# New step orders on five queues in the first stage of a hybrid DeltaNet and attention layer, with part of an inversion on VectorE

## The chip, the cores and the metric

The kernel runs on the eight cores of one Trainium2 chip. Every core executes the same program on its own data, and the cores exchange nothing. The metric is device time in microseconds of the slowest core. An engine runs its own instructions in the order in which they were issued; engines meet only at semaphores.

## The reference, cut to what matters

One encoder layer for a prompt of 2048 rows of width 1024 (16 learned rows are put ahead of it) and a sample of 32 rows. All rows are normalised and multiplied with one projection. From it come keys, values and queries of a gated DeltaNet of 8 heads (after a short causal convolution and SiLU), its gates, and the operands of a sliding-window attention; both outputs go through an output projection, two layer norms and an MLP. What matters here is the DeltaNet's recurrence, evaluated in chunks:

```
qkv = silu(conv4(h @ w_in[:, :CONV_CH]))         # k and q normalised per head
A = strict_lower(beta * (k @ k.T) * decay)       # per head and chunk
T = I + A
W, U = solve(T, beta * exp(G) * k), solve(T, beta * v)
u = U - W @ S
S = exp(G_end) * S + k_decayed.T @ u             # to the next chunk
```

The state S makes the chunks sequential, and every chunk needs the inverse of a unit lower triangular matrix.

## The kernel before, in words

Each core owns 256 rows of the prompt and 4 of the sample. The state at its first row depends on all rows before it, so each core runs the recurrence over its whole prefix, in 18 tiles of up to 128 rows: tile 0 holds the 16 learned rows, tiles 1 to 16 the prompt, tile 17 (SAMPLE) the sample. A core with a shorter prefix has zero rows at the front, so all cores do the same work.

Three stages follow one another, each a program of its own: `keys_stage` (L217, keys, values, gates, the recurrence and the core's own queries), `own_stage` (L1696, outputs and attention), `mlp_stage` (L2426). Between stages all semaphores of the stage are set to zero by `clear_semaphores` (L157): 112 after the first stage, 62 and 21 after the next two, 13 at the end. Each is one instruction, dealt out to four engines.

The first stage is a software pipeline of 18 periods (0 to 17) and 4 own periods (18 to 21). A period computes three projections ("products": one slot of 128 output columns for a block of three tiles, 384 columns wide, 272 in the first block and 288 in the last). A block has nine: one of gates, eight of keys and values. A product is 24 matmuls in one of two PSUM banks, so product g can begin only when ScalarE has evacuated g − 2. In TensorE's `period` (L914) each product is cut into three fills, so nine fills, 0 to 8, and between them stand the small matmuls of the recurrence. In period p the gates are of tile p − 2, the front (keys' products, decayed keys) of p − 3, the values of p − 4, the state of p − 5; the tile being turned is p + 3, the one being normalised p + 4.

One tile's way through the queues is this. TensorE multiplies keys with keys (`key_products`, L806). ScalarE takes the keys' norms (`key_norms`, L1531). VectorE makes strengths and decayed keys (`strengths` L1101, `decayed_keys` L1118), which raises `at_done`. ScalarE then issues four DMAs that write them to a buffer in DRAM (`to_lanes`, L1550), and SyncE loads them back (`load_lanes`, L615) with one matrix in one partition ("lane"), 128 lanes. GpSimd inverts there 32 by 32 blocks, column by column, 31 steps of a multiply and an add, each depending on the one before (`inverses`, L1675). SyncE stores and reloads the result (L625, L634). TensorE joins the blocks (`pair_rows` L817, `pair_update` L829, `from_state` L839, `solve_head` L849, `carry_over` L856, `solve_rest` L863) with VectorE and ScalarE between (`copy_pair_rows` L1149, `place_pair` L1156 and L1490, `residue` L1163, `take_over` L1174, `update` L1179), and `state_update` (L870) with `new_state` (L1187) gives the state for the next tile. The sample tile's steps are done by VectorE in period 21 (`last_inverses`, L1198).

The convolutions bind the same queues by another way. ScalarE's `evacuate_conv` (L1405) copies a product from its bank and writes the first tap into `row`; VectorE adds three taps (`convolve`, L1059); ScalarE applies SiLU to the whole period's rows a period later (`silus`, L1470), with a table load before and after; SyncE stores them (`store_rows`, L572). There is one `row` buffer, so in `evacuate_conv` the write, which also releases the bank, waits for the store of the rows before it:

```
if batch:
    act.wait_ge(s["row_out"], rows_stored(ROWS[batch - 1]))
last = act.activation(out[:, 0:w], bank[:, 0:w], ACT.Copy, scale=tap)
last.then_inc(s["evacuated"], 1)
```

`load_lanes` waits too, until the four DMAs of `to_lanes` have landed:

```
sp.wait_ge(s["at_out"], by(t, 16 * BLOCKS32))
```

At the end of the stage SyncE stores the convolutions' tails (L711), waits for that store, then stores the two states (L714, L716).

Of the kernel before, what the change touches and what calls it, by code (L numbers as in the profile page):

```python
# [23 lines left out]
P = 128  # L24
# [48 lines left out]
SAMPLE, LAST_STEPS = TILES - 1, 2 * (SMALL - 1)  # L73
# [83 lines left out]
def clear_semaphores(nc, sems):  # L157

    with nc.Block() as block:
        @block.sync  # L160
        def _(sp):
            for sem in sems[0::4]:
                sp.sem_clear(sem)

        @block.scalar
        def _(act):
            for sem in sems[1::4]:
                act.sem_clear(sem)

        @block.vector  # L170
        def _(dve):
            for sem in sems[2::4]:
                dve.sem_clear(sem)

        @block.tensor
        def _(pe):
            for sem in sems[3::4]:
                pe.sem_clear(sem)
# [38 lines left out]
def keys_stage(nc, ctx, io, stored, state, e_cum, kept):  # L217
# [43 lines left out]
    lane_t = m.sb("lane_t", [P, 80])  # L261
    rn, u = m.sb("rn", [P, HEADS, HD]), m.sb("u", [P, HEADS, HD])
# [10 lines left out]
    last_term = pre[:, 0, 0:80]  # L273
# [11 lines left out]
    k_norms beta_done kd_done kk_full at_done v_turned v_done at_out lanes_in0 lanes_in1 lane_steps nn_out  # L285
    nn_in even_turned r_full r_copied x_full x_done ks_full rn_first rn_done y_head_full y_head_copied low_full
    low_done y_full u_done s_scaled snew_full state_done masks_copied rel_full rel_copied rel_out skew_out
    bias_in sample_in last_steps last_ks last_rn_first last_rn last_nn_out last_nn_in last_y last_u last_scaled last_snew
# [150 lines left out]
    def lane_steps(t, j=SMALL - 1):  # L439

        return 2 * ((SMALL - 1) * t + j - EMPTY)

    def lane_step(t, j):

        w, n = SMALL - 1 - j, j // SHARES + 1
        shape = [P, n, w]
        term = lane_t[:, 0:n * w].rearrange("l (c r) -> l c r", r=w)
# [8 lines left out]
    def _(sp):  # L456
# [51 lines left out]
        def store_last_inverses():  # L508

            sp.wait_ge(s["last_steps"], LAST_STEPS)  # L510
# [193 lines left out]
        for g in products(PERIODS + OWN_PERIODS - 1):  # L704
            if g in PLAIN:
                store_plain(g)
# [3 lines left out]
        sp.wait_ge(s["conv_done"], len(CONVS))  # L710
        sp.dma_start(io["conv_tails"], tails[:, :, :, :]).then_inc(stored["tails_out"], 16)  # L711
# [10 lines left out]
    def _(pe):  # L722
# [191 lines left out]
        def period(p):  # L914
# [11 lines left out]
            fill(0)  # L926
            if t is not None:
                pair_rows(t)
            fill(1)
            if t is not None:  # L930
                pair_update(t)
            fill(2)
            if f is not None:
                key_products(f)
            fill(3)
            if t is not None:
                from_state(t)
            fill(4)
            if t is not None:
                solve_head(t)  # L940
            fill(5)
            if t is not None:
                carry_over(t)
            if n is not None:
                turn(n, 0)
            fill(6)
            if gates_tile(p) is not None:
                turn_gates(gates_tile(p))
            if t is not None:
                solve_rest(t)  # L950
            fill(7)
            if gates_tile(p) is not None:
                sum_gates(gates_tile(p))
            if t is not None:
                state_update(t)
            if n is not None:
                turn(n, 1)
            fill(8)

        HALVES = (range(0, 4), range(4, KT))  # L960

        def own_period(p):
# [12 lines left out]
            fill()  # L975
            pair_rows(t)
            fill()
            pair_update(t)
            if f is not None:
                key_products(f)  # L980
# [36 lines left out]
    def _(dve):  # L1017
# [180 lines left out]
        def last_inverses(first, end):  # L1198

            if first == 0:  # L1200
                dve.wait_ge(s["lanes_in1"], by(SAMPLE // 2, LANES_IN))
                dve.wait_ge(s["conv_done"], len(CONVS))
            for j in range(first, end):
                w, n = SMALL - 1 - j, j // SHARES + 1
                term = last_term[:, 0:n * w].rearrange("l (c r) -> l c r", r=w)
                _, here, left, right = lane_step(SAMPLE, j)
                if j:
                    dve.wait_ge(s["last_steps"], 2 * j)
                dve.tensor_tensor(term, left, right, ALU.mult).then_inc(s["last_steps"], 1)
                dve.wait_ge(s["last_steps"], 2 * j + 1)  # L1210
                dve.tensor_tensor(here, here, term, ALU.add).then_inc(s["last_steps"], 1)
# [30 lines left out]
        def period(p):  # L1242
            t, f, n, q, ahead = state_tile(p), front_tile(p), turn_tile(p), norm_tile(p), gates_tile(p)
            if values_tile(p) is not None:
                scale_values(values_tile(p))
            if t is not None:
                turn_even(t)
            slot(p - 1, 1)
            if t is not None:
                copy_pair_rows(t)  # L1250
            slot(p - 1, 2)
            if q is not None:
                statistics(q)
            if q is not None:
                norm_shift(q)
            if f is not None:
                strengths(f)
                decayed_keys(f)
                left_keys(f)
            if t is not None:  # L1260
                residue(t)
            if p and norm_tile(p - 1) is not None:
                norm_gain(norm_tile(p - 1))
                norm_rows(norm_tile(p - 1))
            if t is not None:
                take_over(t)
            slot(p, 0)
            if n is not None:
                low(n, 0)
            if ahead is not None:  # L1270
                copy_gates(ahead)
            if t is not None:
                update(t)
            if p % 3 == 1:
                gate_sums(p // 3)
            if ahead is not None:
                copy_sums(ahead)
            if t is not None:
                new_state(t)
# [5 lines left out]
        def own_period(p):  # L1285

            t, f, ahead, last = state_tile(p), front_tile(p), gates_tile(p), p == PERIODS + OWN_PERIODS - 1
            splits = SPLITS.get(p, ())
            scale_values(values_tile(p))
            turn_even(t)  # L1290
            slot(p - 1, 1)
            slot(p - 1, 2)
            if last:
                last_inverses(0, 9)
            copy_pair_rows(t)
            if last:
                last_inverses(9, 14)
            place_pair(t)
            if f is not None:
                strengths(f)  # L1300
                decayed_keys(f)
                left_keys(f)
            if last:
                last_inverses(14, 19)
# [4 lines left out]
            if last:  # L1309
                last_inverses(19, 25)  # L1310
# [5 lines left out]
            if last:  # L1316
                last_inverses(25, SMALL - 1)
# [3 lines left out]
            if last:  # L1321
                last_residue()
# [49 lines left out]
    def _(act):  # L1372
# [116 lines left out]

        def place_pair(t):  # L1490
# [78 lines left out]
        def period(p):  # L1569
# [6 lines left out]
            if t is not None:  # L1576
                place_pair(t)
# [5 lines left out]
            if p - 1 in ROWS:  # L1583
                silus(p - 1)
                act.preload_act_table_set("natural_log_exp_and_others")
            if q is not None:
                normalise(q)
            if f is not None:
                to_lanes(f)
            if p:  # L1590
                slot(p, 0)
            if t is not None:
                copy_head(t)
            if n is not None:
                high(n, 0)
            if p == 0:
                weights_high(6)
# [18 lines left out]
        def own_period(p):  # L1616
# [8 lines left out]
            evacuate(gs[0])  # L1625
            if f is not None:
                to_lanes(f)
            for i in splits[0:1]:
# [41 lines left out]
    def _(pool):  # L1670
# [4 lines left out]
        def inverses(t):  # L1675

            pool.wait_ge(s[f"lanes_in{t % 2}"], by(t // 2, LANES_IN))
            for j in range(0 if t else EMPTY, SMALL - 1):
# [9 lines left out]
        for p in range(PERIODS + OWN_PERIODS):  # L1688
            if state_tile(p + 1) is not None:
                inverses(state_tile(p + 1))  # L1690
        pool.wait_ge(s["bias_in"], 32)
# [1103 lines left out]
```

## Time and profile before

| | us |
|---|---|
| median of 3 runs | 952.69 |
| lowest and highest | 951.64, 979.78 |
| the profiled execution | 955.23 |
| its span on core 3, the slowest | 953.1 |
| spans of all cores | 938.2 to 953.1 |
| first stage, core 3, about | 0 to 624 |
| second stage | 624 to 733 |
| third stage | 733 to 953 |

The trace comes from one execution, the one of 955.23 us. Durations are of core 3. Shares of busy time are means over the whole span, and the three stages are unlike, so windows of single periods say more. Period p begins where TensorE turns the values of tile p − 4 (`turn_values`, L793): period 6 at 171.75 us, period 10 at 280.85, period 11 at 306.83, period 14 at 388.86, period 18 at 490.34, period 21 at 576.18. TensorE ended the stage's last matmuls at about 613.

### The profile page before, as it was taken

The page shows a single profiled execution, that of the slowest core. Times are in us where ns is not written, and L with a number is a line of the kernel's source. Part 1 is how long each engine was busy: PE and PEld are TensorE (multiplying, and loading weights), DVE is VectorE, ACT ScalarE, POOL GpSimd, SP SyncE. Part 2 cuts the span into 40 slices and gives each one's busy share as a digit, 9 for nine tenths or more (in the row PEclk, how much of TensorE's full clock was granted, in tenths as well). Part 3 has the DMA queues.
Part 4 walks back from the last instruction along what each step waited for, and adds up shares of the span by engine and source line. Part 5 has one row for each costly group of instructions (what it writes and reads, how often), then busy time and mean ns, then how long its engine had stood idle before and what let it go on. Part 6 is the DMA issues. An engine that isn't in the chain of part 4 may idle for free. (4 is left out here: it accounts for less than half of the span.)

```text
span 953.1 us, 19673 instructions; the slowest of 8 cores (938.2 to 953.1 us)
## 1 busy us (share of the span) xinstructions
PE 806.0 (85%) x7102; PEld 725.4 (76%) x7102; DVE 601.6 (63%) x1326; ACT 466.7 (49%) x1301; POOL 404.0 (42%) x1044
## 2 busy tenths in 40 slices
PE   1576988999999999998989997549994999999994
PEld 0565777888888778877878886448762899999993
DVE  5755666778778877864767666536553566655554
ACT  3464774675566566655554550045331454543331
POOL 0621157878878878887788780152000000000000
PEclk9976997999899999999999797757997788899998
DMA  5614434342443443436455445360001855565531
GB/s 165 191 35 117 127 91 124 102 111 76 114 116 83 111 105 88 106 84 155 104 147 158 113 126 180 112 188 13 1 34 55 285 159 173 160 188 180 179 92 46
DMA packets 129834, 114.22 MB, mean 120 GB/s; under 512 B 69293, under 2 KB 111957, under 8 KB 129738
## 3 DMA queue, kind: packets, MB, share of 16 engines
q1 hardware_dynamic: 110154, 110.60, 40.6%
q10 hardware_dynamic: 19584, 2.36, 1.7%
q8 instruction: 57, 0.93, 0.4%
q14 instruction: 39, 0.32, 0.1%
HBM read 93.28 MB, written 21.48 MB: 120 GB/s over the span
## 5 line engine op out<-in xcount | busy, mean ns | idle before, releaser
L1682 POOL TENSOR_TENSOR a_lane_t<-a_lane_a,a_lane_n 128x60 f32<-128x60 f32 (+24 forms) x511 | 178.9, 350 | 100.9 <-DMA a_lane_a<-scratch_at_lanes 61.2
L183 PE MATMUL a_product<-a_h_hi,a_w_hi 128*128 128x384 f32 (+4 forms) x544 | 199.8, 367 | 5.4 <-ACT a_row L1439 3.8
L1684 POOL TENSOR_TENSOR a_lane_n<-a_lane_n,a_lane_t 128x60 f32<-128x60 f32 (+24 forms) x511 | 177.2, 347 | 40.0
L184 PE MATMUL a_product<-a_h_lo,a_w_hi 128*128 128x384 f32 (+4 forms) x544 | 182.2, 335 | 0.0
L185 PE MATMUL a_product<-a_h_hi,a_w_lo 128*128 128x384 f32 (+4 forms) x544 | 181.8, 334 | 0.0
L183 PEld LDWEIGHTS a_product<-a_h_hi,a_w_hi 128*128 128x128 f32 x544 | 110.5, 203 | 16.2 <-ACT a_row L1439 4.5
L2596 DVE TENSOR_TENSOR c_w_lo<-c_raw,c_w_hi 128x1024 fp32r<-128x1024 f32 x64 | 78.4, 1225 | 64.0 <-ACT c_w_hi L2541 64.0
L184 PEld LDWEIGHTS a_product<-a_h_lo,a_w_hi 128*128 128x128 f32 x544 | 111.6, 205 | 0.1
L185 PEld LDWEIGHTS a_product<-a_h_hi,a_w_lo 128*128 128x128 f32 x544 | 111.1, 204 | 0.1
L1072 DVE SCALAR_TENSOR_TENSOR a_row<-a_pre,a_taps,a_row 128x384 f32<-128x384 f32 (+2 forms) x156 | 93.9, 604 | 10.3 <-ACT a_row L1439 6.1
L2541 ACT ACTIVATE c_w_hi<-c_raw 128x1024 fp32r<-128x1024 f32 x64 | 67.4, 1054 | 44.5 <-PE c_product L185 39.5
L183 PE MATMUL c_product<-h_t_hi,c_w_hi 128*128 128x260 f32 x256 | 77.7, 304 | 0.0
L185 PE MATMUL c_product<-h_t_hi,c_w_lo 128*128 128x260 f32 x256 | 77.6, 303 | 0.0
L184 PE MATMUL c_product<-h_t_lo,c_w_hi 128*128 128x260 f32 x256 | 77.6, 303 | 0.0
L183 PE MATMUL c_product<-c_mid_hi,c_w_hi 128*128 128x260 f32 x256 | 72.9, 285 | 0.0
L185 PE MATMUL c_product<-c_mid_hi,c_w_lo 128*128 128x260 f32 x256 | 72.3, 283 | 0.0
L184 PE MATMUL c_product<-c_mid_lo,c_w_hi 128*128 128x260 f32 x256 | 72.1, 282 | 0.0
L1403 ACT ACTIVATE a_h_hi<-a_turn 128x512 fp32r<-128x512 f32 (+2 forms) x36 | 20.1, 560 | 105.5 <-PE a_turn L750 105.4
L183 PEld LDWEIGHTS c_product<-h_t_hi,c_w_hi 128*128 128x128 f32 x256 | 55.4, 216 | 1.7 <-issue 1.7
L184 PEld LDWEIGHTS c_product<-h_t_lo,c_w_hi 128*128 128x128 f32 x256 | 55.4, 216 | 0.0
L185 PEld LDWEIGHTS c_product<-h_t_hi,c_w_lo 128*128 128x128 f32 x256 | 55.4, 216 | 0.0
L750 PE MATMUL a_turn<-k_masks,a_x 128*128 128x128 f32 (+1 forms) x136 | 25.2, 315 | 27.6 <-DVE a_x L1045 16.8
(282 smaller groups left out, 1710.3 us busy)
## 6 DMA issues: line engine op xcount, KB each, us to landing
c_raw<-in_w_ff SPq DMA_DIRECT2D x64, 512.0 KB, 3.6
a_lane_a<-scratch_at_lanes SPq DMA_DIRECT2D x72, 128.0 KB, 3.1
a_x<-in_x SPq DMA_DIRECT2D x16, 512.0 KB, 4.3
a_own_landed<-in_w_own SPq DMA_DIRECT2D x10, 512.0 KB, 5.4
a_raw<-in_w_kv SPq DMA_DIRECT2D x9, 512.0 KB, 8.0
k_kc<-scratch_proj SPq DMA_DIRECT2D x18, 256.0 KB, 4.0
a_vc<-scratch_proj SPq DMA_DIRECT2D x18, 256.0 KB, 3.5
scratch_proj<-a_row SPq DMA_DIRECT2D x8, 576.0 KB, 3.5
```

The costliest lines, as they stand in the source:

```text
L183: pe.matmul(out, w_hi, x_hi, start=first, stop=False)
L184: pe.matmul(out, w_hi, x_lo, start=False, stop=False)
L185: return pe.matmul(out, w_lo, x_hi, start=False, stop=last)
L750: last = pe.transpose(turn_bank[:, k * P:k * P + w], x_of(t)[:, j * P:j * P + P], ident[0:w, 0:w])
L1072: last = dve.scalar_tensor_tensor(out, pre[:, p, k:k + n], taps[:, un, k:k + 1], out, ALU.mult, ALU.add)
L1403: act.activation(h_hi[:, 4 * half:4 * half + 4, at_col:at_col + w], heads4(turn_bank)[:, :, 0:w], ACT.Copy).then_inc(s["hi_done"], 1)
L1682: pool.tensor_tensor(term, left, right, ALU.mult).then_inc(s["lane_steps"], 1)
L1684: pool.tensor_tensor(here, here, term, ALU.add).then_inc(s["lane_steps"], 1)
L2541: act.activation(w_hi[:, n % SPLIT, :, :], raw[:, n % STAGED, :, :], ACT.Copy).then_inc(s["w_hi_done"], 1)
L2596: dve.tensor_tensor(w_lo[:, n % SPLIT, :, :], raw[:, n % STAGED, :, :], w_hi[:, n % SPLIT, :, :].bitcast(F32), ALU.subtract).then_inc(s["w ...
```

## The change

Six parts.

1. `clear_semaphores`: SyncE alone clears, with one instruction for each run of neighbouring semaphores.
2. Inverses: for tiles 1 to 16 VectorE does the first 3 of the 31 steps (`first_inverse_steps`, 6 instructions of 128 x 31, 30 and 29) in the middle of the period; GpSimd waits for them (`lane_started`) and does 28. The sample tile's steps go from VectorE to GpSimd, after its loop; SyncE stores them after the last own period's first plain products.
3. SyncE: in periods 0 to 17 `load_lanes` stands ahead of `store_rows` and `load_values`. The store of the convolutions' tails moves from the end into period 21.
4. TensorE: other places of the small matmuls between the nine fills; in own periods `key_products` right after the first fill.
5. VectorE: `new_state` moves to the head of the next period, strengths and decayed keys ahead of `norm_shift`, the gain ahead of them; `copy_pair_rows` goes to ScalarE in main periods.
6. ScalarE: `silus`, which stood before `normalise` and `to_lanes`, stands behind both and behind `place_pair`; in own periods `to_lanes` stands ahead of the first evacuation.

```diff
 def clear_semaphores(nc, sems):
...
+            for first, end in runs:
+                sp.sem_clear(range(first, end))
...
+        def first_inverse_steps(t):
+            dve.wait_ge(s[f"lanes_in{t % 2}"], by(t // 2, LANES_IN))
+            for j in range(FIRST_STEPS):
+                term, here, left, right = lane_step(t, j, lane_first)
+                if lane_started(t, j):
+                    dve.wait_ge(s["lane_started"], lane_started(t, j))
+                dve.tensor_tensor(term, left, right, ALU.mult).then_inc(s["lane_started"], 1)
+                dve.wait_ge(s["lane_started"], lane_started(t, j) + 1)
+                dve.tensor_tensor(here, here, term, ALU.add).then_inc(s["lane_started"], 1)
...
# SyncE, loop over periods
+            if p < PERIODS and f is not None:
+                load_lanes(f)
             if p - 1 in ROWS:
                 store_rows(p - 1)
             if f is not None:
                 load_values(f)
+            if p >= PERIODS and f is not None:
                 load_lanes(f)
...
                 load_first_bias()
+                sp.wait_ge(s["conv_done"], len(CONVS))
+                sp.dma_start(io["conv_tails"], tails[:, :, :, :]).then_inc(stored["tails_out"], 16)
                 load_first_rows()
-                store_last_inverses()
-                load_last_inverses()
...
-        sp.wait_ge(s["conv_done"], len(CONVS))
-        sp.dma_start(io["conv_tails"], tails[:, :, :, :]).then_inc(stored["tails_out"], 16)
```

The new orders of a main period, each where its tile exists:

```
TensorE: turn_values, spread_gates, turn_keys, fill 0, fill 1, key_products, fill 2, pair_rows,
  fill 3, pair_update, fill 4, from_state, fill 5, turn(n, 0), solve_head, fill 6, carry_over,
  turn_gates, fill 7, solve_rest, sum_gates, turn(n, 1), fill 8, state_update
VectorE: new_state(t - 1), scale_values, slot(p - 1, 1), slot(p - 1, 2), statistics, turn_even,
  norm_gain, strengths, decayed_keys, norm_shift, left_keys, norm_rows, residue, slot(p, 0),
  take_over, copy_gates, low(n, 0), first_inverse_steps, gate_sums, update, copy_sums, low(n, 1)
ScalarE: slot(p - 1, 2), decays, key_norms, rstd, copy_pair_rows, normalise, to_lanes, place_pair,
  silus(p - 1) and table load, slot(p, 0), high(n, 0), copy_head, slot(p, 1), high(n, 1), gate_ends
```

## Rows read from the trace of the kernel before

**Rows 1.** The profile's page, busy time, share of the span and instructions of each engine.
```profile
PE 806.0 (85%) x7102; PEld 725.4 (76%) x7102; DVE 601.6 (63%) x1326; ACT 466.7 (49%) x1301; POOL 404.0 (42%) x1044
```

**Rows 2.** Windows of core 3: start:end, length, busy time per engine, granted clock, DMA share, GB/s.
```profile
171.75:388.86 217.11, 205.30 (x2106) 180.42 (x2104) 166.22 (x390) 134.63 (x433) 172.64 (x492) 0.98 0.41 105
280.85:306.83 25.98, 25.22 (x265) 22.22 (x264) 21.91 (x52) 17.32 (x57) 21.24 (x60) 1.00 0.38 94
388.86:490.34 101.48, 92.30 (x1030) 81.48 (x1029) 66.56 (x183) 59.14 (x215) 79.42 (x239) 0.97 0.44 109
444.00:452.00 8.00, 6.81 (x100) 6.15 (x101) 5.53 (x17) 3.94 (x15) 6.59 (x19) 0.79 1.01 260
490.34:576.18 85.84, 77.51 (x811) 69.88 (x809) 54.93 (x135) 45.93 (x146) 66.46 (x185) 0.92 0.48 132
576.18:613.37 37.19, 26.34 (x270) 23.86 (x268) 28.25 (x86) 1.71 (x4) 4.54 (x1) 0.81 0.46 139
```

**Rows 3.** Waits of TensorE, periods 6 to 13: waiter, awaited, total us, times, longest.
```profile
PE a_one L853 <- DVE a_rn L1172: 9.2, 8, 1.5
```

**Rows 4.** Waits of TensorE from 52 to 172 us (periods 1 to 5).
```profile
PE a_one L825 <- DVE a_nn_even L1147: 6.5, 1, 6.5
...
PE a_product L183 <- ACT a_row L1439: 3.8, 2, 2.0
```

**Rows 5.** Timeline, TensorE: start, duration, engine, line, operation, [idle before and its releaser].
```profile
297.69 1.14 PE L860 MATMUL a_one<-a_u,a_at 64*64 64x64 f32 x16
...
299.17 0.42 PE L183 MATMUL a_product<-a_h_hi,a_w_hi 128*128 128x384 f32 x1
...
445.19 0.76 PE L825 MATMUL a_one<-a_nn_even,a_at 32*32 32x32 f32 x32 [3.02 <-DVE a_nn_even L1147]
```

**Rows 6.** Timeline, VectorE, period 10.
```profile
285.36 0.86 DVE L1153 COPY a_work<-a_one 32x256 f32<-32x256 f32 x2 [0.96 <-PE a_one L825]
...
290.26 0.16 DVE L1033 SCALAR_TENSOR_TENSOR a_small<-a_mean_var,a_small 128x1 f32<-128x1 f32 x1 [0.60 <-ACT a_small L1388]
...
290.82 2.16 DVE L1132 SCALAR_TENSOR_TENSOR a_at<-a_fr,a_neg_beta,a_at 128x128 f32<-128x128 f32 x8
...
295.23 1.29 DVE L1039 TENSOR_TENSOR a_x<-a_x,a_gain 128x1024 f32<-128x1024 f32 x1
```

**Rows 7.** Timeline, ScalarE and its DMA issues (ACTq), periods 9 and 10.
```profile
269.54 0.57 ACT L1454 ACTIVATE a_gate_work<-a_product,a_gate_in 8x384 f32<-8x384 f32 x1 [0.63 <-issue]
...
270.59 0.48 ACT L1456 ACTIVATE a_gate_work<-a_product 8x384 f32<-8x384 f32 x1
...
288.53 0.76 ACT L1494 ACTIVATE a_nn<-a_one 32x256 f32<-32x256 f32 x2
...
290.24 1.28 ACT L1475 ACT_TABLE_LOAD   x1
...
291.54 0.84 ACT L1475 ACTIVATE a_row<-a_row 128x768 f32<-128x768 f32 x1
...
293.02 1.03 ACTq L1557 DMA_DIRECT2D scratch_at_lanes<-a_at  x2
...
295.99 0.58 ACT L1439 ACTIVATE a_row<-a_product,a_taps 128x384 f32<-128x384 f32 x1
```

**Rows 8.** The profile's page, DMA issues: count, size, median us from issue to landing.
```profile
scratch_proj<-a_row SPq DMA_DIRECT2D x8, 576.0 KB, 3.5
```

**Rows 9.** Timeline, SyncE's DMA issues, the lane loads of period 10.
```profile
297.29 0.35 SPq L621 DMA_DIRECT2D a_lane_n<-in_lane_one  x1
297.69 1.81 SPq L623 DMA_DIRECT2D a_lane_a<-scratch_at_lanes  x4
```

**Rows 10.** Timeline, SyncE and TensorE, end of the first stage, start of the second.
```profile
612.16 0.50 SPq L711 DMA_DIRECT2D out_conv_tails<-a_tails  x1
...
619.46 0.34 SPq L714 DMA_DIRECT2D out_state_prompt<-k_prompt_state  x1
...
624.54 2.08 PE L1860 MATMUL b_prod<-k_q,k_kc 64*128 64x128 f32 x16 [11.63 <-PEq L159]
```

More of the change, by code:

```diff
@@ L157, in clear_semaphores @@
 def clear_semaphores(nc, sems):
+    nums = sorted(sem.num for sem in sems)
+    runs = [[nums[0], nums[0] + 1]]
+    for num in nums[1:]:
+        if num == runs[-1][1]:
+            runs[-1][1] = num + 1
+        else:
+            runs.append([num, num + 1])
     with nc.Block() as block:
@@ L703, in _ @@
                     load_own_weights(i)
-        for g in products(PERIODS + OWN_PERIODS - 1):
-            if g in PLAIN:
-                store_plain(g)
+        *sooner, latest = products(PERIODS + OWN_PERIODS - 1)
+        for g in sooner:
+            store_plain(g)
+        store_last_inverses()
+        load_last_inverses()
+        store_plain(latest)
         sp.wait_ge(s["product_done"], KV + len(OWN_UNITS))
@@ L926, in period @@
             fill(0)
+            fill(1)
+            if f is not None:
+                key_products(f)
+            fill(2)
             if t is not None:
                 pair_rows(t)
-            fill(1)
+            fill(3)
             if t is not None:
                 pair_update(t)
[L932 to L935, printed above, removed]
+            fill(4)
             if t is not None:
                 from_state(t)
-            fill(4)
+            fill(5)
+            if n is not None:
+                turn(n, 0)
             if t is not None:
                 solve_head(t)
-            fill(5)
+            fill(6)
             if t is not None:
                 carry_over(t)
-            if n is not None:
-                turn(n, 0)
-            fill(6)
             if gates_tile(p) is not None:
                 turn_gates(gates_tile(p))
+            fill(7)
             if t is not None:
                 solve_rest(t)
-            fill(7)
             if gates_tile(p) is not None:
                 sum_gates(gates_tile(p))
-            if t is not None:
-                state_update(t)
             if n is not None:
@@ L958, in period @@
             fill(8)
+            if t is not None:
+                state_update(t)
         HALVES = (range(0, 4), range(4, KT))
@@ L975, in own_period @@
             fill()
+            if f is not None:
+                key_products(f)
             pair_rows(t)
@@ L978, in own_period @@
             pair_update(t)
-            if f is not None:
-                key_products(f)
             fill()
@@ L1196, in copy_relative @@
             dve.tensor_scalar(rel, one1[0:HEADS, 0:REL], float(HD ** 0.5), None, ALU.mult).then_inc(s["rel_copied"], 1)
[L1198 to L1211, printed above, removed]
+        def first_inverse_steps(t):
[7 more added lines that the diff above has]
+                dve.tensor_tensor(here, here, term, ALU.add).then_inc(s["lane_started"], 1)
         def last_residue():
@@ L1253, in period @@
                 statistics(q)
+            if t is not None:
+                turn_even(t)
+            if p and norm_tile(p - 1) is not None:
+                norm_gain(norm_tile(p - 1))
+            if f is not None:
+                strengths(f)
+                decayed_keys(f)
             if q is not None:
@@ L1301, in own_period @@
                 decayed_keys(f)
+            place_pair(t)
+            if f is not None:
                 left_keys(f)
-            if last:
-                last_inverses(14, 19)
             residue(t)
@@ L1309, in own_period @@
             if last:
-                last_inverses(19, 25)
+                last_residue()
             take_over(t)
@@ L1315, in own_period @@
                 copy_gates(ahead)
-            if last:
-                last_inverses(25, SMALL - 1)
+            if f is not None:
+                first_inverse_steps(f)
             update(t)
@@ L1488, in evacuate_plain, with copy_pair_rows @@
                            ACT.Silu if un >= Z_UNIT else ACT.Copy).then_inc(s["plain_done"], 1)
+        def copy_pair_rows(t):
+            act.wait_ge(s["r_full"], t + 1)
+            for e in (0, 64):
+                odd = slice(e + SMALL, e + 2 * SMALL)
+                last = act.activation(work[odd, :, :], one2[odd, 0:HEADS * SMALL].rearrange("p (h c) -> p h c", c=SMALL), ACT.Copy)
+            last.then_inc(s["r_copied"], 1)
         def place_pair(t):
@@ L1582, in period @@
                 rstd(q)
-            if p - 1 in ROWS:
-                silus(p - 1)
-                act.preload_act_table_set("natural_log_exp_and_others")
+            if t is not None:
+                copy_pair_rows(t)
             if q is not None:
@@ L1589, in period @@
                 to_lanes(f)
+            if t is not None:
+                place_pair(t)
+            if p - 1 in ROWS:
+                silus(p - 1)
+                act.preload_act_table_set("natural_log_exp_and_others")
             if p:
                 slot(p, 0)
+            if p == 0:
+                weights_high(6)
+            if n is not None:
+                high(n, 0)
             if t is not None:
                 copy_head(t)
[L1594 to L1597, printed above, removed]
             slot(p, 1)
@@ L1677, in inverses @@
             pool.wait_ge(s[f"lanes_in{t % 2}"], by(t // 2, LANES_IN))
-            for j in range(0 if t else EMPTY, SMALL - 1):
+            if t:
+                pool.wait_ge(s["lane_started"], lane_started(t))
+            for j in range(FIRST_STEPS if t else EMPTY, SMALL - 1):
                 term, here, left, right = lane_step(t, j)
@@ L1690, in _ @@
                 inverses(state_tile(p + 1))
+        inverses(SAMPLE)
         pool.wait_ge(s["bias_in"], 32)
```

76 lines of the change are left out of this document (27 added, 49 removed).

## The prediction

> **What bounds the kernel now.** I read the engine shares first. TensorE is busy 85% of the span [rows 1], but that mean covers three unlike stages, so I cut the span by windows [rows 2]. Nearly all of the change lies in the first stage, so read its steady part: periods 6 to 13 last 217.11 us, 27.1 each, TensorE busy 205.30. Period 10 alone: 25.98 us, TensorE 25.22, VectorE 21.91, GpSimd 21.24, ScalarE 17.32. TensorE is the pace, and its waits are small: 9.2 us over eight periods, on VectorE's residue [rows 3]. So in the steady part a reordering can win about 1 us a period, but lose whatever new wait it makes. The loose time is elsewhere: 8.3 us of idle in periods 18 to 20 (85.84 less 77.51), 10.9 in period 21 (37.19 less 26.34) [rows 2], 6.5 in one wait of period 5 [rows 4], and the passage from the first stage to the second, from 612.16 to 624.54, of which TensorE stands idle 11.63 [rows 10].
>
> **The cycle that I think decides.** TensorE's third product of a period (fills 6 to 8) needs the bank that the period's first product leaves; ScalarE frees it after copying into the row buffer, and for that the earlier period's rows must be stored. Before: the row was written at 295.99, 15.1 us after the start of period 10 (280.85, call it S), done at S+15.7 [rows 7], and TensorE asked at 299.17, S+18.3 [rows 5]. Slack 2.6 us. Three edits eat it together:
>
> 1. ScalarE's queue. The silu, at S+9.4 before (table load at 290.24 [rows 7]), now stands behind the DMA issues for the decayed keys and behind the placed pair. The issues wait for VectorE's decayed keys. Those were done at 292.98 (290.82 plus 2.16), S+12.1 [rows 6]. VectorE's new order takes out ahead of them the pair copy (0.86 and a wait of 0.96) and the shift (0.16 and a wait of 0.60), and puts in the gain (1.29) [rows 6]: S+10.8; with the new state at the head of the period, up to 11.1. Then two pairs of issues at 1.03 [rows 7], S+13.2; the placed pair 0.76, S+14.0; table load 1.28 and silu 0.84 [rows 7] (three units cost about 1.2): the rows are ready at S+16.2 to 16.5.
> 2. SyncE's queue. The lane loads now stand ahead of the row store. They wait until the decayed keys are in DRAM: SyncE went on at 297.29, some 2.1 us after the last issue [rows 9], so S+15.3; then 0.35 and 1.81 us of issuing [rows 9], S+17.6. The row store lands 3.5 us later [rows 8]: S+21.1.
> 3. The copy into the row, 0.58 [rows 7]: the bank is free at S+21.7.
>
> TensorE asks sooner than before, as carry_over (1.07, from 297.69 to the next matmul group at 298.76; its row reads 1.14 [rows 5]) moves behind fill 6: S+17.25. So it stands 4.4 us. From fill 6 to the period's end were 7.66 us (299.17 to 306.83 [rows 2, 5]); with carry_over 8.73. A period with convolutions only becomes 21.7 + 8.7 = **30.4 us**. Every third period's first product is gates, without a row store: its bank is free after silu, the second table load and 1.53 us of evacuation (269.54 to 271.07 [rows 7]), S+16.5+1.28+1.53 = 19.3, so 28.0 us. Periods 6 to 13 hold five of the first kind and three of the second: 152.0 + 84.0 = 236.0 against 217.1, **+18.9**.
>
> **Clock.** A wait of 3.02 us at 445.19 [rows 5] stands beside a granted clock of 0.79 over the 8 us around it [rows 2]: 1.7 us lost. A stall of 4.4 scaled so costs 2.5, five times: **+12**. Ends: 0 and 12.
>
> **Before period 6.** Same exchange with emptier queues. ScalarE holds TensorE's bank twice already, 3.8 us together [rows 4], in periods 1 and 2, and the silu there gets the normalising ahead of it: +2 each. Period 3, the first with decayed keys to issue, I put between, +4; period 4 has the whole delay of the bank (21.7 against 15.7), +6. In period 5 the 6.5 us wait [rows 4] is for the inverses' values, which now have more time: −4. **+10**; ends 0 and +14.
>
> **Periods 14 to 17** last 101.48 us [rows 2]. Statistics and gain have run out here: 1.29 off VectorE's chain for the gain [rows 6], and I estimate as much for the statistics of the same tile; the stall falls from 4.4 to about 1.8, three times 5.4, and its clock about 1 each: **+8.5**; ends −9 (all of TensorE's idle, 101.48 less 92.30, gone) and +15.
>
> **Own periods.** VectorE's chain to the decayed keys is shorter, nothing stands behind a row store there: periods 18 to 20 give back nearly all their 8.3 us, **−8**. In period 21 VectorE drops 62 inverse instructions for 6, and GpSimd, busy 4.54 of 37.19 us [rows 2], takes the sample tile's; those now end last, so of the 10.9 us idle I give back **−6.5**. Ends together −19 and 0.
>
> **The passage.** SyncE waits from 612.16, where the convolution tails' store was issued, to 619.46 before the state's store [rows 10]; stored a period earlier, the tails are long down and the state's own end (about 613.4) decides: **−6.1**. From that store to the second stage's first product are 5.1 us (619.46 to 624.54 [rows 10]), most of it 28 single clears on each of four engines. The range clear is not in this trace. Lower end: one instruction replaces all, −4.7. Upper end: it walks 112 semaphores one by one on one engine, four times 4.7, +14. I take −3.4, nearer the lower, because the nearest rows are single instructions; the next passages, with 62, 21 and 13 semaphores, in proportion: 3.4 × 96/112 = **−2.9**. At their new place in SyncE's queue the tails' wait is for VectorE's last convolution, early in period 21; behind it stand loads for the second stage and tile 16's inverses, which wait for GpSimd longer in any case.
>
> **Costed at nothing.** The six first steps: VectorE is idle 4 us of period 10 [rows 2] and GpSimd, which they relieve, has 4.7 idle; if VectorE's slack went, low(n,1) and the next turn would be late by at most the six. pair_rows, pair_update and state_update only trade places with fills; cover gone, they would cost the pair copy's 0.96 wait each.
>
> **Sum:** 18.9 + 12 + 10 + 8.5 − 8 − 6.5 − 6.1 − 3.4 − 2.9 = +22.5. The profiled execution took 955.23 us (span 953.1, 2.1 around it), so 977.7; it lies 2.5 above the median of the three runs, 952.69. On that basis **about 976 us**.
>
> What the issuing costs is what the stall hangs on. Here two pairs of issues of 1.03 stand in ScalarE's queue, and the lane loads add 2.2 in SyncE's [rows 7, 9]. The Trainium skill, page "DMA: Bandwidth & Descriptors", section "Issuing engines are not separate DMA queues", says that starting DMAs on several engines saves only the sequencer's time to start them, usually small beside the DMA. By that both issue terms would nearly vanish, the stall would be near nothing, and the case is the second rival's. The rows speak against it: 2.1 and 2.2 us beside a landing of 2.1 are not small.
>
> **The rivals.**
> - *The stall is there, but shorter, and the clock holds.* A clock that stays full after a 4 us gap takes 12 off: 964. If the keys come 1.5 us sooner too, eight periods give 10 more back: 954. For it: periods 6 to 13 granted 0.98 on average [rows 2] through many short waits. Against it: 445.19. Within 2%.
> - *No stall: TensorE alone sets the period* (the other side). This decides if the bank is free by S+17.3, that is if the row store does not end up behind the lane loads in effect, or the lane loads' wait is met sooner than 15.3. Then periods stay as they are, 0, and only the end of the stage gains: −27 with its terms, 926 on the median; and if the steady waits of 9.2 [rows 3] and the idle of periods 14 to 17 go too, 908. For it: all four queues have idle time in period 10 [rows 2], so each could in principle meet its neighbours. Against: 4.4 us are missing along a chain in which each link has its row.
> - *The range clear is serial*, +14 instead of −3.4, the later passages +12 (14 × 96/112) instead of −2.9: 32 more, 1,008. Against: nothing in this trace; small chance.
>
> **How the numbers follow.** Forecast 0.42 (its own range 968 to 996); first rival 0.32; no stall 0.21, of it nearly all under the 2% bound (933.6); serial clear 0.05. Two per cent, 934 to 972, is about what this measurement can tell from no change. Slower: forecast less its lower edge, plus the clear, 0.45. Same: 0.34. Faster: 0.21. For 8 in 10 the range leaves out most of the no-stall case, whose upper part it keeps, and the serial clear: 926 to 996.
>
> **What would show it.** Right: TensorE's first matmul of the third product waiting 3 to 5 us for ScalarE's row in two of three periods; SyncE's row store issued after the lane loads, near S+17.6; periods of about 30 and 28; the granted clock under 0.95 in periods 6 to 13; the passage near 3 us. Wrong: periods of 25 to 26.5 with the wait on VectorE's residue still the largest; then the row was stored in time, and step 1 or 2 of the cycle is where to look. A second stage that starts 20 us after the first one's last product would show a serial clear.

## The result

The changed kernel takes 1007.82 us (median of 6; the kernel before 954.57 beside it): a ratio of 1.0548, 95% interval 1.0489 to 1.0607. It is slower, by about 53 us where 23 were forecast, and lies above the range. The profiled execution took 1006.58 us, 1004.5 of it the span of core 3, again the slowest core, so the two traces compare core by core. In some executions of these kernels the cores of one die have a lower granted clock and take longer; the ratios leave those out.

First the windows of core 3 after: start and end, length, busy time of TensorE, its weight loads, VectorE, ScalarE and GpSimd, then the granted clock. They are periods 6 to 13, period 10, 14 to 17, 18 to 20 and 21.

```profile
188.51:451.82 263.31, 228.20 (x2107) 200.12 (x2105) 165.38 (x422) 140.06 (x450) 157.73 (x448) 0.87 0.35 86
...
322.35:356.15 33.80, 29.25 (x266) 25.68 (x264) 21.99 (x56) 17.91 (x61) 19.85 (x57) 0.85 0.29 76
...
451.82:573.02 121.20, 106.23 (x1029) 93.79 (x1029) 68.21 (x199) 62.16 (x226) 75.76 (x225) 0.83 0.37 93
573.02:653.59 80.57, 75.01 (x809) 67.79 (x809) 58.77 (x154) 44.47 (x142) 60.49 (x166) 0.96 0.49 139
653.59:683.45 29.86, 24.35 (x270) 21.96 (x268) 14.97 (x23) 1.71 (x4) 20.61 (x53) 0.83 0.64 208
```

Against [rows 2]: the same matmuls in periods 6 to 13 (2106 and 2107 records) take 263.3 instead of 217.1 us, with the granted clock at 0.87 instead of 0.98. Periods 18 to 21 are shorter, as forecast.

The waits of TensorE in periods 6 to 13 (waiter, awaited, us in total, times, longest), to be read against [rows 3]:

```profile
PE a_product L175 <- ACT a_row L1434: 16.4, 5, 4.4
PE a_one L848 <- ACT a_nn L1496: 9.0, 8, 2.0
PE a_one L827 <- DVE a_nn_even L1149: 5.5, 1, 5.5
PE a_product L175 <- ACT a_gate_work L1451: 3.5, 3, 1.2
```

The wait on VectorE's residue has gone from the top; the first row is the forecast one, in each of the five periods with rows to store, 1.9 to 4.4 us long. The second is a wait that the prediction did not have: the product with the state waits for ScalarE's placed pair, eight times. The third, a single wait for the inverses' values at 229.44, was not forecast either, and what makes it is not shown. The other cores have 0 to 4.6 us of it, and core 3 has the longest periods 6 to 13 of all, where the other seven took 249.6 to 256.2 us.

Period 10 in detail (it starts at 322.35). VectorE, ScalarE, SyncE's DMA issues and TensorE, each line with start, duration and, in brackets, the idle time before it:

```profile
330.89 2.16 DVE L1134 SCALAR_TENSOR_TENSOR a_at<-a_fr,a_neg_beta,a_at 128x128 f32<-128x128 f32 x8
```
```profile
335.06 0.77 ACT L1496 ACTIVATE a_nn<-a_one 32x256 f32<-32x256 f32 x2 [0.67 <-issue]
335.85 1.28 ACT L1470 ACT_TABLE_LOAD   x1
337.15 0.85 ACT L1470 ACTIVATE a_row<-a_row 128x768 f32<-128x768 f32 x1
...
342.76 0.58 ACT L1434 ACTIVATE a_row<-a_product,a_taps 128x384 f32<-128x384 f32 x1 [2.67 <-DMA scratch_proj<-a_row]
```
```profile
336.39 0.36 SPq L619 DMA_DIRECT2D a_lane_n<-in_lane_one  x1
336.80 2.59 SPq L621 DMA_DIRECT2D a_lane_a<-scratch_at_lanes  x4
339.44 0.42 SPq L581 DMA_DIRECT2D scratch_proj<-a_row  x1
```
```profile
343.39 0.69 PE L175 MATMUL a_product<-a_h_hi,a_w_hi 128*128 128x384 f32 x1 [3.39 <-ACT a_row L1434]
```

The silu ended at 338.00, but SyncE began the row store only at 339.44, when the lane loads had been issued; ScalarE could write the row at 342.76; TensorE stood 3.39 us. What came then is the surprise. Windows of the same core around that wait:

```profile
340.00:342.00 2.00, 0.00 (x0) 0.00 (x0) 0.00 (x0) 0.09 (x2) 1.53 (x7) 1.00 0.82 275
342.00:352.00 10.00, 8.61 (x36) 7.58 (x37) 5.01 (x15) 2.53 (x7) 0.36 (x2) 0.50 0.37 79
352.00:354.00 2.00, 2.00 (x24) 1.93 (x25) 1.18 (x3) 0.00 (x0) 1.56 (x6) 0.92 0.05 12
```

From 342 to 352 the granted clock was at its lower level, 1.2 GHz; TensorE worked 8.6 of these ten us and lost some 4 by it (8.61 at half speed), behind a wait of 3.4.

### The profile page after: what moved, and what is told of

It reads as the page before. It is cut to its first block and busy times, and to the rows that moved or that the text cites. A ratio compares the mean times of both kernels' runs of the same rounds, so it can differ in the third digit from the quotient of the medians.

```text
span 1004.5 us, 19479 instructions; the slowest of 8 cores (981.4 to 1004.5 us)
## 1 busy us (share of the span) xinstructions
PE 833.5 (83%) x7102; PEld 748.3 (74%) x7102; DVE 593.8 (59%) x1340; ACT 476.1 (47%) x1327; POOL 390.4 (39%) x1004
## 5 line engine op out<-in xcount | busy, mean ns | idle before, releaser
L175 PE MATMUL a_product<-a_h_hi,a_w_hi 128*128 128x384 f32 (+4 forms) x544 | 209.7, 386 | 52.6 <-ACT a_row L1434 38.6
L1688 POOL TENSOR_TENSOR a_lane_t<-a_lane_a,a_lane_n 128x75 f32<-128x75 f32 (+6 forms) x491 | 169.4, 345 | 214.7 <-DVE a_lane_n L1209 137.9
L176 PE MATMUL a_product<-a_h_lo,a_w_hi 128*128 128x384 f32 (+4 forms) x544 | 192.6, 354 | 0.0
L177 PE MATMUL a_product<-a_h_hi,a_w_lo 128*128 128x384 f32 (+4 forms) x544 | 192.4, 354 | 0.0
L1690 POOL TENSOR_TENSOR a_lane_n<-a_lane_n,a_lane_t 128x75 f32<-128x75 f32 (+6 forms) x491 | 173.2, 353 | 38.5
L175 PEld LDWEIGHTS a_product<-a_h_hi,a_w_hi 128*128 128x128 f32 x544 | 118.2, 217 | 63.1 <-ACT a_row L1434 40.5
L1074 DVE SCALAR_TENSOR_TENSOR a_row<-a_pre,a_taps,a_row 128x384 f32<-128x384 f32 (+2 forms) x156 | 93.9, 610 | 55.0 <-ACT a_row L1434 51.4
L176 PEld LDWEIGHTS a_product<-a_h_lo,a_w_hi 128*128 128x128 f32 x544 | 120.0, 221 | 0.0
L177 PEld LDWEIGHTS a_product<-a_h_hi,a_w_lo 128*128 128x128 f32 x544 | 119.7, 220 | 0.0
L175 PEld LDWEIGHTS c_product<-h_t_hi,c_w_hi 128*128 128x128 f32 x256 | 48.7, 190 | 1.7 <-issue 1.7
L175 PEld LDWEIGHTS c_product<-c_mid_hi,c_w_hi 128*128 128x128 f32 x256 | 48.2, 188 | 0.2
```

The costliest lines, as they stand in the source:

```text
L175: pe.matmul(out, w_hi, x_hi, start=first, stop=False)
L176: pe.matmul(out, w_hi, x_lo, start=False, stop=False)
L177: return pe.matmul(out, w_lo, x_hi, start=False, stop=last)
L1074: last = dve.scalar_tensor_tensor(out, pre[:, p, k:k + n], taps[:, un, k:k + 1], out, ALU.mult, ALU.add)
L1688: pool.tensor_tensor(term, left, right, ALU.mult).then_inc(s["lane_steps"], 1)
L1690: pool.tensor_tensor(here, here, term, ALU.add).then_inc(s["lane_steps"], 1)
```

## The experiments

**Theory A**: the row store behind the lane loads and the late silu hold the row buffer, with it the bank; every wait that this makes costs its own length and then a stretch at half clock. **Theory B**: the time is lost through TensorE's new order or GpSimd's later start, and the wait is only where it shows; or the clock is low for another reason than the waits.

**One edit undone, the lane loads.** In SyncE's loop:

```diff
-            if p < PERIODS and f is not None:
-                load_lanes(f)
             if p - 1 in ROWS:
                 store_rows(p - 1)
```

(and `load_lanes` behind `load_values` in all periods).

> The changed kernel with one edit undone: SyncE stores the rows ahead of the lane loads again. Theory A (the row store behind the lane loads and the late silu hold ScalarE's row buffer, with it the bank of TensorE's third product; the lost clock follows from these waits): in period 10 the silu ended 15.7 us after the period's start and the store began at 17.1, so the store comes 1.4 earlier and the wait falls from 3.4 us to about 2; over eleven periods 15 us, and with part of the lost clock 980 to 995. Theory B (the wait is only where a late TensorE order shows, the time is lost through the new order of its small matmuls or through GpSimd's later start): the wait moves to another place, 1000 to 1008.

Measured: 987.71 us, ratio 1.0376 (1.0332 to 1.042). The profile (core 7) has the wait on ScalarE's row in periods 6 to 13 at 7.8 us instead of 16.4, and the placed pair's as before:

```profile
PE a_one L845 <- ACT a_nn L1493: 9.7, 7, 2.0
PE a_product L175 <- ACT a_row L1431: 7.8, 4, 2.6
```

As A says; about 20 us of the loss hang on this edit (16 by the two ratios, each taken against the kernel before run beside it).

**The other edit undone, the silu.** In ScalarE's period `silus(p - 1)` and its table load stand between `copy_pair_rows` and `normalise` again.

> The changed kernel with the other edit undone: the silu stands ahead of the normalising and of the decayed keys' DMA issues again, SyncE's order stays as changed. Theory A: the rows are ready near 12 us after the period's start, but their store still stands behind the lane loads, which end at 17.1 and a little more, so the wait stays at 3 us or more and the time at 1000 to 1010. Theory B: no change either. A third view, that the place of the silu by itself costs the time: 950 to 970.

Measured: 997.69 us, ratio 1.0442 (1.0388 to 1.0496). No gain of 40 us or more, which rules the third view out, but 10 us better where A had next to nothing (the two intervals just touch), and the longest wait on the row is 1.8 us where A had 3 or more. The waits of periods 6 to 13 (core 0) tell why: the wait for the placed pair has grown, as table loads and silu now stand ahead of it, and hides a part of the one for the row.

```profile
PE a_one L848 <- ACT a_nn L1496: 18.2, 8, 2.6
PE a_product L175 <- ACT a_row L1434: 6.8, 5, 1.8
```

**Both undone.**

> Both edits undone, everything else as changed (TensorE's and VectorE's new orders, the steps on VectorE, pair copy on ScalarE, the end of the stage). Theory A: the rows are stored by 16 us after the period's start, the wait on ScalarE's row is gone from the steady periods, periods 6 to 13 fall from 263 us to 215 to 225, the granted clock there rises from 0.87 to 0.95 or more; time 940 to 955. Theory B: the wait goes to the placed pair or to the inverses' values, the clock stays near 0.87, time above 985.

Measured: 964.40 us, ratio 1.0147 (1.0091 to 1.0203): 43 us back (38 by the ratios), more than 20 and 10, because either edit alone keeps the row late. But A's numbers were missed: the time by 9 us, periods 6 to 13 by 21. The windows and waits of periods 6 to 13 (core 3):

```profile
174.10:420.41 246.31, 225.88 (x2106) 198.60 (x2105) 163.87 (x422) 140.32 (x450) 162.74 (x448) 0.89 0.36 91
```
```profile
PE a_one L845 <- ACT a_nn L1493: 20.1, 8, 2.6
```

No wait for a row is left, and a single one, 2.3 to 2.6 us a period, on the placed pair. The clock is still at 0.89 on this core. All eight cores have this wait, 17.8 to 21.0 us in total, but their clocks go from 0.89 to 0.98 and their periods 6 to 13 from 246.3 down to 226.5 us. Either the wait is enough to lower the clock, though not every time (A), or the clock has another cause (B). The next two kernels tell these apart.

**The placed pair ahead.** From the last kernel:

```diff
             if p - 1 in ROWS:
                 silus(p - 1)
+            if t is not None:
+                place_pair(t)
+            if p - 1 in ROWS:
                 act.preload_act_table_set("natural_log_exp_and_others")
             if q is not None:
                 normalise(q)
             if f is not None:
                 to_lanes(f)
-            if t is not None:
-                place_pair(t)
```

> As the run with rows first and silu back, and the placed pair straight behind the silu, ahead of table load, normalising and DMA issues. There one wait of 2.3 to 2.6 us a period was left, TensorE's product with the state on ScalarE's placed pair, which stood behind the normalising (308.66 to 309.90) though its input was ready near 306.8; the granted clock was 0.89 in periods 6 to 13. Theory A (each such wait costs itself and then some us of half clock): without it the periods fall from 30.8 to 26 to 26.5 us, the clock to 0.97, time 964 less 35 to 45, 918 to 930, under the run with the end of the stage alone (934). Theory B (the clock is low for another reason, the denser mix of work on the other engines): the wait goes, the clock stays near 0.89, 945 to 955.

Measured: 935.43 us, ratio 0.9787 (0.969 to 0.9885). Windows of the slowest core (5), periods 6 to 13 and 14 to 17:

```profile
172.44:390.29 217.85, 207.43 (x2104) 181.49 (x2105) 165.05 (x422) 140.05 (x449) 161.47 (x449) 0.98 0.43 105
390.29:497.04 106.75, 99.93 (x1028) 88.22 (x1029) 68.38 (x199) 62.17 (x225) 76.29 (x224) 0.89 0.44 106
```

With the wait gone, periods 6 to 13 take what they took before the change, at the clock of before, with TensorE's and VectorE's new orders and the steps on VectorE still in place. So those cost nothing there, against B. Over the eight cores (medians) these periods are 6 us shorter than before, 213.7 against 219.5, and periods 14 to 17 are 4 longer, 105.4 against 101.5, so all the new orders together win next to nothing: the time is that of the end of the stage alone (below). It is 5 us above the upper end of what A expected. In this trace the core's periods 14 to 17 are at 0.89, 5 us longer than core 3's before, and its third stage took 211.4 us at 0.91, where cores 0 to 3 took 204.8 to 205.9 at 0.96. The start of period 18 sums up the first stage, as median of the eight cores: 488.1 us before, 564.7 in the changed kernel, 528.5 with both edits undone, 491.5 here.

**The waits filled.** The changed kernel, nothing undone, with work that nobody needs in TensorE's two waits:

```diff
+                keep_busy(3 * p, f, 6)
                 from_state(t)
...
                 solve_head(t)
+                keep_busy(3 * p, f, 18 if p % 3 else 6)
             fill(6)
```

`keep_busy` issues so many matmuls of 384 columns into a bank that is free then.

> The changed kernel with every order and wait as it is, and TensorE kept busy in its two waits of periods 5 to 17: 6 extra matmuls, 384 wide, ahead of the product with the state, and 18 (6 where the third product waits for gates) ahead of the third product; they write into a bank that nobody reads then, so this is work that the kernel doesn't need. Theory A (the waits themselves cost some 2 us a period, the fallen clock behind them twice that): the waits on ScalarE's row shrink to what the extra work leaves, the clock in periods 6 to 13 goes from 0.87 to 0.97 or more, periods with rows to store last 29.5 to 30.5 and the others 28 (the length that the prediction's chain gave without any clock loss), time 1007 less 30 to 45: 962 to 977. Theory B (the clock is low whatever TensorE does in the waits): the clock stays at 0.87 and the time at 1005 or above.

Measured: 982.08 us, ratio 1.0279 (1.0197 to 1.0362). The kernel does 264 matmuls more (7366 in place of 7102) and is 26 us faster. Windows of the slowest core (4), periods 6 to 13 and period 10, and its third product in period 10 (which starts at 311.73):

```profile
192.64:433.47 240.83, 232.61 (x2263) 206.25 (x2261) 164.57 (x422) 139.68 (x450) 158.88 (x448) 0.99 0.37 93
311.73:343.21 31.48, 29.80 (x289) 26.42 (x288) 21.26 (x56) 17.89 (x61) 19.82 (x56) 1.00 0.36 85
```
```profile
329.30 3.39 PE L919 MATMUL a_fr<-a_h_hi,a_w_hi 128*128 128x384 f32 x18
334.21 0.45 PE L175 MATMUL a_product<-a_h_hi,a_w_hi 128*128 128x384 f32 x1 [1.53 <-ACT a_row L1443]
```

The bank comes no earlier (22.5 us after the start of the period, 21.0 without the filling), yet from there to the period's end are 9.0 us instead of 12.8. The clock is 0.99, and 0.98 to 1.00 on every core. This is the clearest sign for A: the orders were left alone, and the clock came back. The time is 5 us above A's upper end; the periods themselves lie near its numbers (the steady ones average 30.1 on this core, 29.7 as median of eight).

**The end of the stage alone**, on the kernel before: clearing by ranges, the tails stored in period 21, the sample tile's inverses on GpSimd.

> The kernel before with the end of the stage alone: semaphores cleared by ranges, the tails stored a period earlier, the sample tile's inverses on GpSimd instead of VectorE; all step orders and the other tiles' inverses as before. The changed kernel's trace shows 9.2 us less for the passage, 1.5 less for the next one and 7.4 less for period 21: theory A and B both say 934 to 940 if these parts are independent of the step orders, 945 to 950 if period 21 does not gain without them (GpSimd has then to do all 31 steps of the sample tile after its loop).

Measured: 934.11 us, ratio 0.9823 (0.9776 to 0.987). Faster than both kernels, at the number expected, though GpSimd does all steps of the sample tile.

**The clearing alone**, on the kernel before.

> The kernel before with the clearing of semaphores by ranges alone. The prediction has 3.4 us for the first passage and 2.9 for the others: 946 (6 under the kernel before). If the range is walked one semaphore at a time: 980 or more. From the changed kernel's trace (5.1 us from the last state store to the second stage's first product before, 1.4 after; 1.5 less at the next passage): 946 to 948.

Measured: 947.75 us, ratio 0.9928 (0.9897 to 0.996), 6.1 us less. TensorE's wait ahead of the second stage's first product, 11.63 before [rows 10], is 8.9 here (medians of eight cores: 10.8 and 7.1) and 1.9 with the whole end of the stage:

```profile
PE b_prod L1852 <- PEq L166: 8.9, 1, 8.9
```

**Parts that could be kept.** Three kernels on top of the end of the stage: the changed orders of the own periods; the first inverse steps on VectorE; both.

> The end of the stage and the changed orders of the four own periods, with all orders of the main periods and the other tiles' inverses as before. In the run with the end alone periods 18 to 20 lasted 84.6 us, with the changed orders 77.9 to 80.6. Theory A (the loss came from the main periods' orders alone): both gains stand together, 934 less 4 to 8: 925 to 931. Theory B (the own periods gain only with GpSimd relieved by VectorE's first steps): no gain, 932 to 936.

> The end of the stage and the first three inverse steps of tiles 1 to 16 on VectorE, all step orders as before but for these six instructions behind the gates' copies. Theory A: GpSimd needs 24 us a tile instead of 26 to 27, but waits for VectorE late in the period; VectorE's 1.4 us stand ahead of the update; only the 5 to 8 us in which TensorE waits for the inverses' values (periods 5, 15, 16, 19) can be won, 928 to 936. Theory B (VectorE and GpSimd get in each other's way): VectorE's other work is stretched, 938 to 950.

> The end of the stage, the own periods' changed orders and the first steps together, main orders as before. Theory A: gains add up where they do not share a wait; 922 to 930. Theory B: 932 or above.

Measured: own orders 934.26 us, ratio 0.9783 (0.9739 to 0.9827), no better than the end alone, as B had it. The first steps alone ran from 939 to 967 us in four executions; that is no answer. Both together 928.90 us, **ratio 0.9736 (0.970 to 0.9771)**, the fastest kernel of this study. In the profile of the own orders period 19 still has a wait of 4.5 us on the inverses' values, with both it has none there. Periods 18 to 20, as medians of eight cores, took 85.2 us with the end alone, 84.3 with the own orders, 84.3 with the first steps (traced in the execution of 939 us) and 78.8 with both; so in these traces the own orders gain only once GpSimd is relieved. The 5 us between this kernel and the end alone is about the sum of their uncertainties, and it is not shown that it beats that one.

## Why the prediction was wrong

The direction was right, and the forecast wait was there. The step that failed is one term of the sum, the **clock**: 12 us in periods 6 to 13 and 3 in periods 14 to 17 were forecast, 15 in all, where core 3 lost 37 to 48 and the eight cores, as medians, 28 to 35. By the steps of the prediction, core 3 against core 3, and beside it the differences of the medians of all eight cores:

| step | forecast | core 3 | eight cores |
|---|---|---|---|
| before period 6 | +10 | +16.8 (188.51 less 171.75) | +19.1 |
| periods 6 to 13, the waits | +18.9 | +16.3 to 23.3 | +15.1 to 19.0 |
| periods 6 to 13, the clock | +12 | +22.9 to 29.9 | +14.6 to 18.5 |
| periods 14 to 17 | +8.5 | +19.7, of it clock 13.9 to 17.6 | +19.2, of it clock 13.1 to 16.4 |
| periods 18 to 20 | −8 | −5.3 | −6.2 |
| period 21, to TensorE's last matmul | −6.5 | −6.9 | −6.6 |
| passage to the second stage | −9.5 | −9.7 | −8.9 |
| after it | −2.9 | −9.4 | −8.4 |
| sum | +22.5 | +51.4 | |

Two estimates bound the clock's share. The lower is how much longer TensorE was busy with the same matmuls (228.20 less 205.30); the upper is the length of the window times what the granted clock lacks to 1 (0.13 of 263.31 less 0.02 of 217.11), which also counts the waits themselves. The waits are what is left of the 46.2 (33.6 for the eight cores). In periods 6 to 13 the typical core lost 33.6 us, close to the 30.9 forecast; there the sum falls short on the slowest core, and in periods 14 to 17 and before period 6 on all of them.

- *The cycle.* Forecast and measured on core 3, from the start of period 10: decayed keys 10.8 and 10.7 (330.89 plus 2.16), placed pair 14.0 and 13.5, silu 16.2 and 15.7, lane loads issued 17.6 and 17.0, rows stored 21.1 and 20.4, bank free 21.7 and 21.0. Each link held within 0.7 us. TensorE asked at 17.65 instead of 17.25, so it stood 3.4 us, not 4.4. (Two sums in the prediction are a little off: the lane loads come to 17.5, not 17.6, and the time to 975.2, not 976.) Undoing both edits took the wait away altogether.
- *What failed.* "From fill 6 to the period's end ... 8.73": it became 12.8 (343.39 to 356.15), since the granted clock was at its lower level until 352. The prediction scaled one row, 1.7 us lost after a wait of 3.02, to 2.5 for 4.4, and gave gate periods none, nor the periods before 6. The trace before had larger dips than that row. These are two windows of core 3 before; the first comes behind the 6.5 us wait of period 5, which ended at 146.29, the second holds a wait of 1.50 and lost 3.4 us (0.34 of 10.00):

```profile
146.00:155.00 9.00, 8.71 (x91) 7.70 (x93) 6.52 (x15) 3.31 (x6) 7.51 (x20) 0.50 0.22 71
238.00:248.00 10.00, 8.50 (x52) 7.51 (x52) 6.85 (x11) 5.17 (x12) 8.36 (x22) 0.66 0.66 169
```
```profile
239.99 1.28 PE L853 MATMUL a_one<-a_rn,a_nn 64*64 64x64 f32 x16 [1.50 <-DVE a_rn L1172]
```

The loss is not in proportion to the wait. In the changed kernel, waits of 1.0 and 1.2 us in period 6 left the clock at 1.00, while waits of 1.1 and 1.2 us in period 9 went with a clock of 0.89 over its 30.7 us. Period 15 has a single wait, 1.41 us, that ends at 494.6; these are windows of core 3, the period up to 494.0 and the rest of it:

```profile
482.39:494.00 11.61, 10.76 (x142) 9.41 (x140) 8.28 (x22) 6.29 (x34) 9.65 (x26) 1.00 0.07 11
494.00:512.00 18.00, 17.22 (x112) 15.55 (x112) 5.85 (x20) 9.71 (x24) 10.07 (x37) 0.55 0.46 117
```

The rest ran at half clock nearly throughout. Filling the waits gave 240.8 us for periods 6 to 13 on the slowest core and 237.3 as the median of eight, where the prediction without its clock term had 236.0.
- *What was not seen.* The wait on the placed pair: the prediction puts `place_pair` behind the DMA issues when it times the silu, yet does not ask who waits for the pair itself. It takes 0.3 to 2.0 us of every steady period of the changed kernel, and is all that is left with both edits undone.
- *Before period 6.* There are 19.0 us in four waits on ScalarE's row, the longest 7.8, where the trace before had 3.8 [rows 4]; this rise of 15 is near the 14 forecast. A wait of 4.1 us on the gates' evacuation was not forecast, and no clock was counted here. With both edits undone period 6 starts at 173.6 as median of eight cores, against 188.5 and, before, 169.5; so most of it hangs on the same two edits.
- *The end of the stage* was right within 1 us in both its terms, and by the run of the clearing alone in the others: 6.1 us for the 6.3 that the prediction gave to all four passages. A serial walk over the range is excluded; that its rival named 1,008 us, nearly the time measured, is chance.
- *After it.* The third stage, from its first matmul on, took 204.9 us against 215.4, with no edit in it that works there. In the trace before, cores 0 to 3 ran it at a granted clock of 0.89 (215.2 to 215.4 us) and cores 4 to 7 at 0.95 (206.5 to 208.0); in the changed kernel's trace, and in that of the clearing alone, all eight ran it at 0.96 in 204.8 to 205.9. So some 10 us of core 3's difference are no effect of the change, and without them core 3 would have lost about 61 us between these two traces.
- *Issuing.* By the Trainium skill, page "DMA: Bandwidth & Descriptors", section "Issuing engines are not separate DMA queues", the time to start a DMA is usually small beside the DMA. For one lane load the trace agrees: about 0.65 us of issuing beside a median of 2.8 to landing. But four stand in a row and took SyncE 2.59 us, against 3.3 until the store behind them had landed (339.44 to 342.76), and taking them, with the wait ahead of them, out of its way was worth about 20 us of the time: in this kernel the measurement decides, and the rival that leaned on that rule fell.
- *The chances.* 0.45 for slower was the largest, but the range ended at 996 with the clock's upper end put at the very value that was taken, 12, so that no end of that term stood for a larger loss.

## What to carry to other kernels

A wait of TensorE that is new in every period should be priced twice, once for its length and once for what is lost at half clock behind it, which over periods 6 to 13 was about as much, and behind a single wait of 1 to 1.5 us anything from nothing to some 8 us; bound that from the longest dips in the trace, not by scaling one. When an instruction moves in an in-order queue, follow each of its results to the reader, the small ones too. And a change of six parts is worth taking apart: here its end alone gave 18 us, while two moves, of the silu and of the lane loads, cost about 40, and the late place of `place_pair` another 29.

## What the runs showed that was not expected

- More work made the kernel faster: 264 extra matmuls in TensorE's waits took 26 us off (1007.8 to 982.1).
- One wait of 2.3 to 2.6 us per period of 31 went with a granted clock of 0.89 over 246 us on the slowest core, and of up to 0.98 on others with the same wait; with it removed, the clock was 0.94 to 1.00 and the periods 3.4 us shorter (median of eight cores), more than the wait.
- Clearing by ranges in place of 112 single clears: SyncE's last store of the first stage was issued at 683.93 and the second stage's first product started at 685.35, 1.4 us later, against 4.7 before (619.85 to 624.54). The 5.1 us of the prediction counts from the store ahead of that one.
